# Reordered half-products, moved small jobs and fewer small products in a two-block fp32 layer kernel

## What was changed

Four things. (1) In `gemm_part` the loop over the tiles of a chunk is split in two: all first-half products of the chunk behind the wait for `w1_done`, then all second-half products behind the wait for `w2_done`. (2) In the delta net the 16 products (4 per job) that spread `bk` along rows go away, with the 4 ScalarE copies of their result and the 4 GpSimd products; the factor is taken into the per-partition scales instead. (3) In both attentions ScalarE divides the exponentials by their sums, and TensorE transposes them; before, ScalarE made diagonal tiles of the reciprocals and TensorE multiplied by them. The number of TensorE instructions there is the same. (4) 14 job instances get pauses of their own, and six modulation chunks move by 1 to 4 places in the stream.

```diff
+PLACES = {
+    ('bias',): (2, 2, 4, 1, 2, 4, 6, 0, 4, 1, 2, 4, ...),
+    ('convq', 'q', 1): (0, 3, 1, 4, 2, 1),
+    ('gdn', 0): (3, 1, 1, 1, 2, 2, ...),
+    ('modend', 0, 2): (1,), ('modend', 1, 0): (3,), ('modend', 1, 5): (4,), ('retain', 0, 2): (5, 1, 2, 3, 4, 1, 1),
+    ('retain', 0, 3): (4, 2, 2, 3, 5, 0, 1), ('retain', 1, 0): (4, 1, 3, 3, 4, 1, 1),
+    ('retain', 1, 3): (4, 5, 2, 3, 4, 1, 1), ('setup',): (2, 2, 0, 1, 1), ('sparse', 0, 1): (4, 1, 1, 4, 3, 1),
+    ('sparse', 0, 3): (5, 1, 1, 4, 3, 1), ('xpose', 2, 0): (8, 1, 1), ('xpose', 2, 1): (3, 4, 1),
+    ('xpose', 2, 3): (10, 1, 1),
+}
+MODS = {94: 3, 107: 4, 124: 3, 154: -2, 160: -1, 166: 2}
+def pauses(job):
+    return PLACES.get((job.kind, *job.at), PAUSES.get(job.kind, ()))
...
-    for at, c in puts:
-        by.setdefault(at, []).append(c)
+    for i, (at, c) in enumerate(puts):
+        by.setdefault(at + MODS.get(i, 0), []).append(c)
...
 def gemm_part(j):
-            e.wait_ge(*w2_done.after(j))
+            e.wait_ge(*w1_done.after(j))
...
                     for i in range(2):
-                        o, a = ps[i][:, 0:n], slice(128 * i, 128 * i + 128)
-                        fp(o, x1[:, a], b1[:, kk, :], k == 0, False)
-                        q = fp(o, x2[:, a], b2[:, kk, :], False, end)
+                        fp(ps[i][:, 0:n], x1[:, 128 * i:128 * i + 128], b1[:, kk, :], k == 0, False)
...
                         fp(o, b1[:, kk, a], x1, k == 0 and ct % 2 == 0, False)
+            e.wait_ge(*w2_done.after(j))
+            for kk in range(m):
...
+                        q = fp(ps[i][:, 0:n], x2[:, 128 * i:128 * i + 128], b2[:, kk, :], False, end)
...
                         q = fp(o, b2[:, kk, a], x2, False, end)
...
 def attend (TensorE)
-                fp(b0[:, 256 * h:256 * h + 128], L0[:, h, :], r0)
-                fp(b0[:, 256 * h + 128:256 * h + 256], L1[:, h, 0:128], r1)
-                q = fp(b1[:, 128 * h:128 * h + 128], L1[:, h, 128:256], r1)
+                e.transpose(b0[:, 256 * h:256 * h + 128], L0[:, h, :], ident)
+                e.transpose(b0[:, 256 * h + 128:256 * h + 256], L1[:, h, 0:128], ident)
+                q = e.transpose(b1[:, 128 * h:128 * h + 128], L1[:, h, 128:256], ident)
...
 ScalarE, attentions
-            for u in range(4):
-                q = copy(quarter(st(J, "s"), u), ident, scale=rcol[:, u:u + 1])
+            for h in range(2):
+                copy(L0[:, h, :], L0[:, h, :], scale=rcol[:, h:h + 1])
+                q = copy(L1[:, h, :], L1[:, h, :], scale=rcol[:, 2 + h:3 + h])
...
 gdn (TensorE)
-                e.wait_ge(*gdn_dve.after("eq", bt))
-                for u, h, n, c in G.U:
-                    q = fp(quarter(b, u), G.bk[:, u:u + 1].to_broadcast([128, 128]), ident)
...
 gdn (ScalarE)
-                copy(flat2(G.PP), b[:, :]).then_inc(*gdn_act.step("br", bt))
...
 gdn (VectorE)
-                    q = stt(G.AT[:, u, :], quarter(a, u), G.rk4[:, u:u + 1], G.GM[:, u, :], MUL, MUL)
+                    q = stt(G.AT[:, u, :], quarter(a, u), G.bk[:, u:u + 1], G.GM[:, u, :], MUL, MUL)
...
 gdn (GpSimd)
-                tt(flat2(G.AT), flat2(G.AT), flat2(G.PP), MUL).then_inc(*gdn_pool.step("at", bt))
-                e.wait_ge(*gdn_pool.after("at", bt))
```

More of the change, by code:

```diff
@@ L167 @@
 }
+PLACES = {
+    ('bias',): (2, 2, 4, 1, 2, 4, 6, 0, 4, 1, 2, 4, 1, 2, 4, 1, 2, 4, 1, 2, 4, 1, 2, 4, 1, 2, 4, 1, 2, 4, 1, 2, 4, 1, 2, 4, 1),
+    ('convq', 'q', 1): (0, 3, 1, 4, 2, 1),
+    ('gdn', 0): (3, 1, 1, 1, 2, 2, 2, 2, 2, 2, 2, 2, 2, 2, 2, 2, 2, 2, 2, 1, 1, 1, 1, 1, 4, 1, 1),
+    ('modend', 0, 2): (1,), ('modend', 1, 0): (3,), ('modend', 1, 5): (4,), ('retain', 0, 2): (5, 1, 2, 3, 4, 1, 1),
[7 more added lines that the diff above has]
+    return PLACES.get((job.kind, *job.at), PAUSES.get(job.kind, ()))
 USES = {
@@ L176 @@
     "rope": ["+s", "", "+b +z -b@rope_dve.sin -s@rope_dve.cos&rope_pe.swap -z@rope_dve.sum"],
-    "moba": ["+a +b -a@moba_dve.m0 -b@moba_dve.m1", "", "", "+s", "-s@moba_pe.pt +c +d -c@moba_act.pt0 -d@moba_act.pt1",
+    "moba": ["+a +b -a@moba_dve.m0 -b@moba_dve.m1", "", "", "", "+c +d -c@moba_act.pt0 -d@moba_act.pt1",
              "+f -f@moba_act.out +s", "-s@moba_dve.lo"],
@@ L183 @@
     "z": ["+s", "-s@z_dve.silu"],
-    "gdn": ["", "+a +b -a@gdn_dve.gl -b@gdn_act.br", "", "+a +b -a@gdn_dve.at3 -b@gdn_dve.qk3",
+    "gdn": ["", "+a -a@gdn_dve.gl", "", "+a +b -a@gdn_dve.at3 -b@gdn_dve.qk3",
             "+a +b -a@gdn_act.vb3 -b@gdn_act.kx3", "+a -a@gdn_act.xx",
@@ L198 @@
     "qn": ["+s", "", "+b", "-b@qn_act.root", "-s@qn_dve.inv"],
-    "sparse": ["+a +b -a@sp_dve.l01 -b@sp_dve.l11", "", "", "+s", "-s@sp_pe.pt +c +d -c@sp_act.pt0 -d@sp_act.pt1",
+    "sparse": ["+a +b -a@sp_dve.l01 -b@sp_dve.l11", "", "", "", "+c +d -c@sp_act.pt0 -d@sp_act.pt1",
                "+f -f@sp_act.out"],
@@ L276, in program @@
     tA, tB = two(sm[:, 128:144]), two(sm[:, 144:160])
-    c2, wi, gsc, beg = sm[:, 160:176], two(sm[:, 176:208]), sm[:, 208:224], sm[:, 232:240]
+    c2, wi, gsc = sm[:, 160:176], two(sm[:, 176:208]), sm[:, 208:224]
     lane_sm = [sm[:, 240 + 48 * i:288 + 48 * i] for i in range(2)]
@@ L283, in program @@
     gsp, shp = sm[:, 464:480], sm[:, 480:496]
+    krt = sm[:, 496:512]
     GQ, GK, GV = carve(0, 8, S), carve(2048, 8, S), carve(4096, 8, S)
@@ L443, in inline @@
         job = Job(kind, *at)
-        for seg in range(len(PAUSES.get(kind, ())) + 1):
+        for seg in range(len(pauses(job)) + 1):
             phase(job, seg)
     def enqueue(q, jobs, seg=0):
-        q.append([[(j, s, (PAUSES[j.kind] + (0,))[s]) for j in jobs
-                   for s in range(seg, len(PAUSES[j.kind]) + (j is jobs[-1]))],
-                  PAUSES[jobs[0].kind][seg - 1] if seg and PAUSES[jobs[0].kind] else 0])
+        q.append([[(j, s, (pauses(j) + (0,))[s]) for j in jobs
+                   for s in range(seg, len(pauses(j)) + (j is jobs[-1]))],
+                  pauses(jobs[0])[seg - 1] if seg and pauses(jobs[0]) else 0])
     def step_jobs():
@@ L598, in evacuate @@
                 enqueue(short, [job], 2)
-            elif kind != "ga" and len(PAUSES.get(job.kind, ())) > 0:
+            elif kind != "ga" and len(pauses(job)) > 0:
                 enqueue(short, [job], 1)
@@ L905, in __init__ @@
             self.gl, self.ekd, self.oss, self.orr = sml[:, 0:2], sml[:, 2:4], sml[:, 4:8], sml[:, 8:12]
-            self.bk, self.egq, self.vsc, self.ksc = sml[:, 12:16], sml[:, 16:18], sml[:, 18:22], sml[:, 22:26]
-            self.rk4, self.rq4 = rk[:, 4 * bt:4 * bt + 4], rq[:, 4 * bt:4 * bt + 4]
+            self.bk, self.egq, self.vsc, self.ksc = sml[:, 12:16], sml[:, 16:18], sml[:, 18:22], sml[:, 22:24]
+            self.rk4, self.rq4, self.krt4 = (v[:, 4 * bt:4 * bt + 4] for v in (rk, rq, krt))
             self.U = [(u, self.h0 + u // 2, u % 2, slice(128 * (u % 2), 128 * (u % 2) + 128)) for u in range(4)]
@@ L1066, in gemm_part @@
                 k = k0 + kk
-                end = k == kt - 1
                 if b["fresh"] and (k % 2 == 0):
@@ L1081, in gemm_part @@
                         fp(o, b1[:, kk, a], x1, k == 0 and ct % 2 == 0, False)
+            e.wait_ge(*w2_done.after(j))
+            for kk in range(m):
+                k = k0 + kk
+                end = k == kt - 1
+                x1, x2 = operand(b, k + b["k0"])
+                if b["orient"] == "TM":
+                    for i in range(2):
+                        q = fp(ps[i][:, 0:n], x2[:, 128 * i:128 * i + 128], b2[:, kk, :], False, end)
+                else:
+                    for ct in range(-(-n // 128)):
+                        a = slice(128 * ct, min(128 * ct + 128, n))
+                        o = ps[ct // 2][0:a.stop - a.start, 256 * (ct % 2):256 * (ct % 2) + 256]
                         q = fp(o, b2[:, kk, a], x2, False, end)
@@ L1148, in attend @@
             for h in range(2):
-                r0, r1 = quarter(st(J, "s"), h), quarter(st(J, "s"), 2 + h)
-                fp(b0[:, 256 * h:256 * h + 128], L0[:, h, :], r0)
-                fp(b0[:, 256 * h + 128:256 * h + 256], L1[:, h, 0:128], r1)
-                q = fp(b1[:, 128 * h:128 * h + 128], L1[:, h, 128:256], r1)
+                e.transpose(b0[:, 256 * h:256 * h + 128], L0[:, h, :], ident)
+                e.transpose(b0[:, 256 * h + 128:256 * h + 256], L1[:, h, 0:128], ident)
+                q = e.transpose(b1[:, 128 * h:128 * h + 128], L1[:, h, 128:256], ident)
             q.then_inc(*sig)
@@ L1206, in gdn @@
             if seg == 1:
-                hold(e, J, "a", "b")
+                hold(e, J, "a")
                 e.wait_ge(*bd_dve.after("g"))
                 for u, h, n, c in G.U:
-                    fp(quarter(a, u), gd[:, n, h:h + 1].to_broadcast([128, 128]), tri)
-                e.wait_ge(*gdn_dve.after("eq", bt))
-                for u, h, n, c in G.U:
-                    q = fp(quarter(b, u), G.bk[:, u:u + 1].to_broadcast([128, 128]), ident)
```

(44 more changed lines are left out.)

## The program it belongs to

```python
# delta net, per head and chunk
a_mat = where(strict, (kb @ k.T) * gamma, 0)       # kb = k * beta
t_mat = inverse(eye + a_mat)
u = t_mat @ (v * beta);   w = t_mat @ (kb * exp(gc))
qk = (q @ k.T) * gamma
v_new = u - w @ state
o = (q * exp(gc)) @ state + qk @ v_new
state = state * glast + (k * exp(gc[-1] - gc)).T @ v_new
# both attentions
p = softmax(logits);  out = p @ v
# second block, per layer
mod = silu(c) @ w_mod + b_mod                      # shift, scale, gate
h = rmsnorm(x) * (1 + scale) + shift;  y = h @ w_in
```

## The kernel as it stood

| | |
|---|---|
| median of 3 runs | 1954.91 us (1953.28 to 1960.38) |
| the profiled execution: its own time | 1957.05 us |
| its span in the profile | 1955.2 us |
| TensorE matmul busy | 1857.7 us (95%), 13206 instructions |
| TensorE weight load busy | 1738.3 us (89%) |
| VectorE busy | 1698.6 us (87%), 2200 instructions |
| ScalarE busy | 1233.6 us (63%), 1911 instructions |
| GpSimd busy | 228.9 us (12%), 144 instructions |
| DMA | 535.82 MB, mean 274 GB/s |
| mean granted TensorE clock | 0.977 |

### One profiled run, no edit

The page is one execution under the profiler, slowest core; times in us unless marked ns, Lnnn a source line. Parts: engine busy times, 40 slices in busy tenths (PEclk is TensorE's granted clock), DMA queues, the critical chain, the costliest instruction groups (busy, mean ns, idle before and its releaser), DMA issues.

```text
span 1955.2 us, 33776 instructions
## 1 busy us (share of the span) xinstructions
PE 1857.7 (95%) x13206; PEld 1738.3 (89%) x13206; DVE 1698.6 (87%) x2200; ACT 1233.6 (63%) x1911; POOL 228.9 (12%) x144
## 2 busy tenths in 40 slices
PE   6999999999999999899999999899999989998998
PEld 5888799999997899889998997898888879988887
DVE  7887997988798799999999997898888889897886
ACT  6667654744664674656765666755667775656773
POOL 0000041042010001222000000042210003232000
PEclk9999998999999999899999999999999999999999
DMA  8887776868898897688989997777788868786985
GB/s 287 261 271 248 258 241 218 286 211 276 302 356 318 283 309 241 223 289 294 318 308 344 331 328 244 273 255 255 246 267 307 272 222 301 227 278 209 331 290 183
DMA packets 258523, 535.82 MB, mean 274 GB/s; under 512 B 23608, under 2 KB 28733, under 8 KB 257341
## 3 DMA queue, kind: packets, MB, share of 16 engines
q1 hardware_dynamic: 257933, 531.44, 80.2%
q10 hardware_dynamic: 432, 2.23, 0.3%
HBM read 531.50 MB, written 2.10 MB: 273 GB/s over the span
## 4 chain that ended last, share of the span: by engine, by line
PE 41%; DVE 13%; ACT 5%; issue 4%; POOL 1%; DMA 1%; ACTq 0%; DVEq 0%; SPq 0%
PE ps L151 41%; DVE ring_r L1881 4%; ACT w L1431 2%; DVE macc L1881 2%; DVE AR_r L1881 1%; POOL AR L2478 1%; DMA ring<-in_w_in 1%; ACT stg L1437 1%; DVE stg L1873 1%; DVE AR L1873 1%; DVE stg L1881 1%; DVE AR L1881 1%; ACT L1437 1%; DVE stg L1878 0%; ACT stg L1431 0%
## 5 line engine op out<-in xcount | busy, mean ns | idle before, releaser
L151 PE MATMUL ps<-hh_r,w 128*128 128x256 f32 (+1 forms) x3500 | 865.5, 288 | 12.0 <-DVE ring_r L1881 6.8
L151 PE MATMUL ps<-hlo,ring_r 128*128 128x256 f32 x3116 | 758.9, 285 | 0.0
L1881 DVE SCALAR_TENSOR_TENSOR ring_r<-ring,w 128x1024 fp32r<-128x1024 f32 x495 | 621.5, 1275 | 115.6 <-ACT w L1431 114.4
L151 PEld LDWEIGHTS ps<-hh_r,w 128*128 128x128 f32 (+1 forms) x3500 | 671.2, 192 | 19.3 <-DVE ring_r L1881 8.1
L1431 ACT ACTIVATE w<-ring 128x1024 fp32r<-128x1024 f32 x495 | 511.3, 1055 | 179.0 <-PE ps L151 84.7
L151 PEld LDWEIGHTS ps<-hlo,ring_r 128*128 128x128 f32 x3116 | 596.7, 192 | 0.9 <-issue 0.5
L151 PE MATMUL ps<-w,AR_r 128*128 128x512 f32 x608 | 240.2, 395 | 2.7 <-DVE AR_r L1881 2.7
L151 PE MATMUL ps<-hlo,AR_r 128*128 128x256 f32 (+1 forms) x900 | 223.9, 287 | 0.0
L1881 DVE SCALAR_TENSOR_TENSOR AR_r<-AR,w 128x1024 fp32r<-128x1024 f32 (+1 forms) x150 | 187.7, 1262 | 34.0 <-ACT w L1431 33.6
L151 PE MATMUL ps<-ring_r,AR_r 128*128 128x512 f32 x520 | 203.8, 392 | 0.0
L151 PE MATMUL ps<-AR 128*128 128x64 f32 (+5 forms) x1340 | 182.7, 298 | 21.2 <-DVE AR L1877 10.9
(11 more groups left out here) (223 smaller groups left out, 2475.4 us busy)
## 6 DMA issues: line engine op xcount, KB each, us to landing
ring<-in_w_in SPq DMA_DIRECT2D x314, 512.0 KB, 5.0
ring<-in_w_mod SPq DMA_DIRECT2D x141, 512.0 KB, 5.8
ring<-in_w_up SPq DMA_DIRECT2D x126, 512.0 KB, 5.5
ring<-in_w_down SPq DMA_DIRECT2D x66, 512.0 KB, 5.9
ring<-in_w_out SPq DMA_DIRECT2D x64, 512.0 KB, 5.5
AR<-in_w_in SPq DMA_DIRECT2D x63, 512.0 KB, 5.4
AR<-in_w_up SPq DMA_DIRECT2D x50, 512.0 KB, 5.4
AR<-in_w_mod SPq DMA_DIRECT2D x38, 512.0 KB, 5.9
```

Source lines behind the costliest of these rows:

```text
L151: return e.matmul(o, l, x, start=start, stop=stop, skip_group_check=True)
L1881: return e.scalar_tensor_tensor(o, a, s, b, op0, op1)
```

## Expected

The prediction took TensorE to bound the kernel nearly everywhere, and summed gains of 6 us (first halves first), 3 us (small products) and 2 us (moved pauses and chunks) to 11 us, from 1955 to 1944 us, range 1928 to 1960 us.

## On the chip

New time over old: 0.9883, so faster.

| | before | after |
|---|---|---|
| median of 4 runs each | 1956.35 us (1953.28 to 1960.38) | 1934.38 us (1927.57 to 1938.73) |
| ratio | | 0.9883, 95% interval 0.9842 to 0.9925 |
| the profiled execution: its span | 1955.2 us | 1928.2 us |
| TensorE matmul busy, instructions | 1857.7 us, 13206 | 1834.6 us, 13102 |
| VectorE busy | 1698.6 us | 1688.6 us |

The kernel became faster by 22 us (1.2%), inside the forecast range (1928 to 1960 us) and twice the forecast gain of 11 us.

A forecast was written before the change was run, and what follows sets the result against it.

The forecast's parts named there:

- TensorE bounds the kernel, so only fewer instructions or less idle time can win: Whole kernel: TensorE is busy 95% of the span; gains come only from fewer instructions or less of its idle time.
- the 97 us of idle: Whole span: TensorE's idle time, 1955.2 less 1857.7 us, about 20 us of it at the untouched start.
- First halves first: Chunks in `gemm_part`: nine waits for second halves shrink by at most 0.94 us each, 8.5 us at most, 6 taken.
- Smaller products: Delta net and attentions: 16 products go for 2.4 us, with a wait; attention transposes give nothing; 3 us in all.
- The wait of 2.9 us for `sm`: Delta net: a TensorE wait of up to 2.9 us that would go with the 16 removed products.
- Moved pauses and chunks: Gaps behind ScalarE and VectorE, and stretches such as 700 to 800 us: 2 us gained, uncertain in both directions.
- The gap that it named: TensorE's 8.3 us behind `stg`, an example of the gaps that moved pauses and modulation chunks act on.
- The sum: Whole kernel: gains of 6 + 3 + 2 = 11 us, from 1955 to 1944 us.
- The other side: Where VectorE is full, moved work puts waits at TensorE's queue head: two stretches lose 11 us each, giving 1968 us.

The follow-up runs named there:

- e1_small_only: The kernel before with only the smaller delta net and attention products of the change: 1962.71 us against 1957.82 us, ratio 1.0018.
- e3_order_only: The kernel before with only the new order in a chunk, first-half products first: 1956.00 us, ratio 0.9987.
- e6_all_but_bias: The kernel before with the new pauses except the bias job's, and the six moved modulation chunks: 1942.52 us, ratio 0.9929.
- e5_bias_pauses: The kernel before with only the bias job's own pauses: 1951.19 us against 1956.83 us, ratio 0.9966.
- e2_places_only: The kernel before with only the new pauses and the six moved modulation chunks: 1936.53 us, ratio 0.9886.
- e4_after_products: The kernel after with the 72 attention transposes written as products with the identity: 1933.39 us, ratio to the kernel before 0.9885.

## Review

### Why the prediction came out as it did

**The main cause of the measured outcome is the new placing of small jobs and modulation chunks.** With only the new pauses and the six moved chunks in the kernel before, it took 1936.5 us against 1957.8 us (ratio 0.9886, 0.9872 to 0.9900), where the whole change gives 0.9883. The mechanism, where it was followed, is a wait at the head of TensorE's queue and the low clock that came with it. In its clearest case TensorE stood 6.9 us before a product of the bias table job, whose input VectorE made behind six instructions of other work; 4 us into the wait the granted clock fell to 0.5 for 10.2 us, and from 780 to 800 us 84 TensorE instructions were done. With that job's pauses alone 139 were done, at a clock of 1.00, and the kernel was 6.7 us faster (ratio 0.9966). The other moves without this one gave 13.9 us (ratio 0.9929). They lie in several small steps; the one that was read in the profile made 49 us of work into 44 us, by 1.9 us less idle time and a clock of 1.00 in place of 0.93.

In the profiled executions TensorE's idle time is 97.5 us before and 88.8 us with the new places alone, and the time at a clock of 0.5 is 90 us and 74 us. At 0.5 two products of 256 columns stand 213 ns apart in place of 120, so 16 us less of it are worth about 7 us, an estimate from these distances. Together that is some 16 of the 21 us between the two spans; the rest is not assigned. The mean granted clock over the runs says the same: 0.977 before, 0.984 with the new places. The low clock is not only a matter of waits: four of its 20 stretches in the kernel before (at 305.2, 335.9, 400.8 and 1011.8 us) begin with no wait of 1.5 us or more close before them.

How far a wait and the low clock go together is read from the traces. In the kernel before, 15 of the 20 stretches at 0.5 begin during a wait of TensorE of 1.7 us or more, or at most 1.5 us after its end; four have no such wait (those above), and the last begins at 1953.8 us, after TensorE's last instruction. Six waits of 1.5 us or more (the longest 3.1 us, from 163.6 us) have no such stretch. The bias product is the clearest comparison: in the four kernels where TensorE waits 6.9 to 7.2 us before it (before, `e1_small_only`, `e3_order_only`, `e6_all_but_bias`) 10.2 us at 0.5 begin 3.9 to 4.8 us into the wait; with 1.2 us in its place (`e5_bias_pauses`, `e2_places_only`) there are none near it; in the kernel after a wait of 2.2 us there has 3.4 us. What sets the clock is not shown.

Step by step:

- *TensorE bounds the kernel, so only fewer instructions or less idle time can win.* Half right. Idle time did matter, but the 97 us of idle that the forecast counted leave out the clock: besides its own length of 6.9 us the wait before the bias product came with 10.2 us at a clock of 0.5, 7 of them after its end. And fewer instructions did not win by themselves.
- *First halves first: 6 us.* Too large. With the first-half products first and nothing else changed, the ratio was 0.9987 (0.9978 to 0.9996), 2.5 us. Nine waits of 15.4 us for second halves became waits of 11.0 us, 8.3 of them for first halves. The forecast took a wait for the second half as if the first half had been there all the time, but the row names only what came last: the two longest waits shrank from 5.0 and 3.1 us to 3.7 and 1.9 us, while those of 2.1 and 0.6 us did not shrink.
- *Smaller products: 3 us, of which the attention transposes nothing.* Wrong in its count, and the 3 us did not come. The forecast read the wrong row for the attention products (`AR,stg` is the moving and then the stationary operand of other jobs; theirs is `stg,AR`, x132) and took one written product for one instruction. The change removed 104 instructions, worth 11.6 us at 112 ns. Yet with this part alone the kernel was not faster, 1.0018 (1.0006 to 1.0031), about 3.5 us slower. ScalarE's divisions take longer than the diagonal tiles did (21.2 against 15.1 us) and TensorE waits 13.9 us before the transposes where it waited 8.3 us before the products; that the one makes the other is argued from these rows, not tested alone. The wait of 2.9 us for `sm` that was to go did not go either: 3.9 us behind VectorE's `sm` now stand before other products.
- *Moved pauses and chunks: 2 us, uncertain both ways.* **This is the step that failed**: it measured 22 us by its ratio. The forecast sized it by the number of jobs moved (it said 14; 15 have new pauses) and not by the waits they stand at. The gap that it named, 8.3 us behind `stg`, grew to 12.3 us with the moves alone; the gain came from others. The profile before had the price of the clearest one: the row below (TensorE behind VectorE's `AR`, two waits, the longer one 6.9 us), and the stretch from 700 to 800 us, whose 11 us of idle time the forecast counted and whose clock of 0.92 it quoted without giving it microseconds.

  ```profile
  PE ps L151 <- DVE AR L1877: 10.9, 2, 6.9
  ```
- *The sum, 11 us.* The terms 6 + 3 + 2 measured 2.5, -3.5 and 22.3, which add up to 21.3 of the 22 us. That the range held the time was luck: two terms were too high, and the smallest, given as uncertain both ways, was short by 20 us.
- *The other side: new waits at the head of TensorE's queue, 1968 us.* The mechanism was the right one, mostly with the sign turned round: such waits were there before, and the change shortened more of them than it made longer (the bias product waits 1.2 us in place of 6.9, the attention products 12.3 us in place of 8.3, with the moves alone).

Left open: which of the other moved jobs and chunks make the 13.9 us, jobs and chunks not having been tried apart; and whether transposes in place of products are worth anything within the new schedule. With products put back in the kernel after, 72 more instructions were issued and the median was 1933.4 us against 1934.4 us, in runs that scatter by 15 us.

### What to carry to other kernels

Where each engine runs a static order, look for the few longest waits of the bounding engine and for a low granted clock around them, and price both together; here one job made later by four chunks gave 6.7 us, and a hundred instructions less gave nothing. Take the price of a moved job from the wait it stands at, not from how many jobs move. Before believing a count of removed instructions, look at what the engine then waits for: the work that replaced them on ScalarE probably stood on the same path.

### What the runs showed of the hardware

- A written float32 product of 128 by 128 was two instructions, a transpose of the same size one: the attentions had 144 instructions for 72 written products in the kernel before and 72 for 72 transposes in the kernel after, and with products put back (`e4_after_products`) the count rose from 13102 to 13174. At a granted clock of 1.00 the product instructions stood 112 ns apart and the transposes 109 ns (medians within the groups). From the first start to the next instruction a group of six took 1.26 to 1.33 us as products in the kernel before and 0.57 to 0.61 us as transposes in the kernel after.
- At a granted clock of 0.5 the transposes of one group stood 213 ns apart (kernel after, from 1324.6 us: 1.16 us for six), and so did products of 256 columns (213 ns in the kernels before and after, where the distance at 1.00 is 120 and 119 ns).
- TensorE's products of 256 columns stood 120 ns apart in the kernel before, which adds twice in a row into the same place, 120 ns with the new order alone (`e3_order_only`) and 119 ns in the kernel after, which both add in four places by turns.
